# Third expert pair of layer 0 in other buffers, and cached memory keys woven into the prompt's memory attention

### Which function is being tuned?

```python
def memory_attention(q, mk, mv):
    logits = jnp.einsum('blhd,bmhd->bhlm', q, mk).astype(F32) * (q.shape[-1] ** -0.5)
    p = jax.nn.softmax(logits, axis=-1).astype(mv.dtype)
    return jnp.einsum('bhlm,bmhd->blhd', p, mv)
...
mem_out = memory_attention(mq, mem_k[l], mem_v[l])
mixed = jnp.concatenate([tok, mem_out], axis=-1) @ w_o[l]
x = layer_norm(DEEPNORM_ALPHA * x + mixed, ln1_g[l], ln1_b[l])
ffn = hierarchical_moe(x, w_group[l], b_group[l], w_route[l], b_route[l], w_up[l], w_down[l])
x = layer_norm(DEEPNORM_ALPHA * x + ffn, ln2_g[l], ln2_b[l])
...
# in hierarchical_moe, for the experts of a group:
up = jnp.einsum('td,edf->tef', t, w_up[g])
gate, val = jnp.split(up, 2, axis=-1)
hid = jax.nn.silu(gate) * val * comb[:, g, :, None]
out = out + jnp.einsum('tef,efd->td', hid, w_down[g])
```

### What was edited?

In layer 0, too, the third pair's first expert now has buffers of its own: up weights in the memory of the normalized columns, down weights in that of the norm parameters, whose load moves behind the third pair. The cached keys of two sequences are turned and copied in each step of the prompt's loop, each into a place of its own; the batches of `keep_clock` in these stages go. ScalarE rounds all output weights behind that loop, and the projection waits for them slice by slice. The samples' turned weights and values go between halves of the first projection tiles. In layer 1 the cached keys and output weights are requested at an earlier semaphore.

```diff
+        WU_NEXT, WD_NEXT = view(x_cols_t, 0, KD, 512), [view(ln_t, 0, 2, D), view(mem_kv_t, 0, 2, D)]
...
-        mkcT = view(work, 4096, 4, 2 * ML).rearrange("p b (a t) -> p b a t", a=2)
+        mkcT = [view(t, o, 2, ML) for t, o in [(big, 9216 + 512 * k) for k in range(6)] + [(ring, 8480), (work, 7168)]]
...
-                    sp.wait_ge(S("tok_done"), 2)
+                    sp.wait_ge(S("fs_pv"), DB // 2)
                 else:
...
+                    sp.wait_ge(S("fs_pv"), DB // 2)
+                    sp.wait_ge(S("tk_cp"), 2 * NT + FH // 2)
                 for b in range(DB):
                     sp.dma_start(mkc[:, b], cache_mem_k[l, b].rearrange("(t p) h d -> p t (h d)", p=P)) \
...
-                sp.dma_start(to_up, w_up[1].rearrange("g e (p k) f -> p (g e) k f", p=P)[:, 4 + j]).then_inc(S("third_in"), 16)
+            def third_pair(l, to_up, to_down, j):
+                sp.dma_start(to_up, w_up[l].rearrange("g e (p k) f -> p (g e) k f", p=P)[:, 4 + j]).then_inc(S("third_in"), 16)
                 if j:
-                    up_weights(1, 4, 0, (0,))
-                    sp.wait_ge(S("down_done"), PAIRS + 1)
-                sp.dma_start(to_down, w_down[1].rearrange("g e (p k) f -> p (g e) k f", p=P)[:, 4 + j]) \
+                    up_weights(l, 4, 0, (0,))
+                    sp.wait_ge(S("down_done"), PAIRS * l + 1)
+                sp.dma_start(to_down, w_down[l].rearrange("g e (p k) f -> p (g e) k f", p=P)[:, 4 + j]) \
                     .then_inc(S("third_in"), 16)
-            def next_experts_of_layer_1():
-                sp.wait_ge(S("small_out"), 96)
-                third_pair(WU_NEXT, WD_NEXT, 0)
-                ln_params(3)
-                sp.wait_ge(S("up_done"), PAIRS + 1)
-                third_pair(WU[1], WD[1], 1)
-                down_weights(1, 8, 0)
-                sp.wait_ge(S("up_done"), PAIRS + 2)
-                up_weights(1, 3, 1)
-                sp.wait_ge(S("down_done"), PAIRS + 2)
+            def next_experts(l):
+                s = PAIRS * l
+                if l:
+                    sp.wait_ge(S("small_out"), 96)
+                third_pair(l, WU_NEXT, WD_NEXT[l], 0)
+                if l:
+                    ln_params(3)
+                sp.wait_ge(S("up_done"), s + 1)
+                third_pair(l, WU[1], WD[1], 1)
+                down_weights(l, 8, 0)
+                sp.wait_ge(S("up_done"), s + 2)
+                up_weights(l, 3, 1)
+                sp.wait_ge(S("down_done"), s + 2)
                 for b in (2, 3):
-                    down_weights(1, 4 + b, b)
-                sp.wait_ge(S("up_done"), PAIRS + 3)
-                up_weights(1, 4, 0, (1,))
-                sp.wait_ge(S("down_done"), PAIRS + 3)
-                down_weights(1, 9, 1)
-                sp.wait_ge(S("up_done"), PAIRS + 4)
-                up_weights(1, 5, 1)
-                sp.wait_ge(S("down_done"), PAIRS + 4)
+                    down_weights(l, 4 + b, b)
+                sp.wait_ge(S("up_done"), s + 3)
+                up_weights(l, 4, 0, (1,))
+                sp.wait_ge(S("down_done"), s + 3)
+                down_weights(l, 9, 1)
+                if l == 0:
+                    ln_params(1)
+                sp.wait_ge(S("up_done"), s + 4)
+                up_weights(l, 5, 1)
+                sp.wait_ge(S("down_done"), s + 4)
                 for b in (2, 3):
-                    down_weights(1, 8 + b, b)
+                    down_weights(l, 8 + b, b)
...
                     down_weights(l, b, b)
-                if l == 0:
-                    ln_params(1)
-                else:
-                    next_experts_of_layer_1()
-                with sp.Fori(1 if l == 0 else 3, NE // 4) as r:
+                next_experts(l)
...
-            def mem_prompt_attention(l):
-                n0 = ST * l
+            def mem_attention(l):
...
                         if n0 + i:
...
-                for s in range(ST + 2):
-                    if 2 <= s < ST:
-                        mem_logits(l, s)
-                    if 1 <= s <= ST:
-                        turn(s - 1)
-                    if s >= 2:
-                        values(s - 2)
-            def mem_sample_attention(l):
-                n0 = DB * l
-                def turn(b):
-                    if n0 + b >= 2:
-                        pe.wait_ge(S("mk_cp"), n0 + b - 1)
+                def keys(b):
+                    if k0 + b:
+                        pe.wait_ge(S("mk_cp"), k0 + b)
                     for a in range(2):
                         for m in range(2):
                             o = P * (2 * a + m)
-                            last = tr(bank(2 + b % 2, o, o + P), mkc[:, b, m, P * a:P * a + P], ident)
+                            last = tr(bank(7, o, o + P), mkc[:, b, m, P * a:P * a + P], ident)
                     last.then_inc(S("mk_tr"), 1)
-                pe.wait_ge(S("mk_in"), 16 * DB * (l + 1))
-                pe.wait_ge(S("qmb"), l + 1)
-                turn(0)
-                turn(1)
-                for c in range(DB // 2):
-                    if c + 1 < DB // 2:
-                        turn(2 * c + 2)
-                        turn(2 * c + 3)
-                    if c == 0:
-                        keep_clock(7, 3)
-                    pe.wait_ge(S("mk_cp"), n0 + 2 * c + 2)
+                def sample_logits(c):
+                    pe.wait_ge(S("mk_cp"), k0 + 2 * c + 2)
                     for a in range(2):
                         for b in (2 * c, 2 * c + 1):
                             rr = (32 * (b % 4), 32 * (b % 4) + 32)
-                            last = mm(bank(b // 4, 0, ML, rows=rr), qmb[:, a, 16 * b:16 * b + 32], mkcT[:, b % 4, a, :],
+                            last = mm(bank(b // 4, 0, ML, rows=rr), qmb[:, a, 16 * b:16 * b + 32], mkcT[b][:, a, :],
                                       start=(a == 0), stop=(a == 1), skip_group_check=True)
                     last.then_inc(S("ms_l"), 1)
-                keep_clock(7, 2)
+                for i in range(ST):
+                    turn(i)
+                    if i + 2 < ST:
+                        mem_logits(l, i + 2)
+                    if i == 0:
+                        pe.wait_ge(S("mk_in"), 16 * DB * (l + 1))
+                        pe.wait_ge(S("qmb"), l + 1)
+                    keys(2 * i)
+                    if i == ST - 1:
+                        sample_logits(0)
+                        sample_logits(1)
+                    values(i)
+                    keys(2 * i + 1)
+                sample_logits(2)
+                sample_logits(3)
+            def sample_weights_turned(l):
...
                         o = P * (2 * g + m)
                         last = tr(bank(2, o, o + P), mexp[:, g, P * m:P * m + P], ident)
...
                     for k in range(KD):
+                        if j == 10 * l:
+                            pe.wait_ge(S("wo_lo"), KD * l + k + 1)
...
-                pe.wait_ge(S("wo_lo"), KD * (l + 1))
                 pe.wait_ge(S("mp_ev"), ST * (l + 1))
-                project_tile(l, 0)
+                project_tile(l, 0, (0,))
+                sample_weights_turned(l)
+                project_tile(l, 0, (1,))
+                sample_values(l)
+                pe.wait_ge(S("mk_cp"), DB * (l + 1))
+                project_tile(l, 1, (0,))
                 mem_sample_columns(l)
                 pe.wait_ge(S("route_in"), 16 * 7 * (l + 1))
-                project_tile(l, 1)
+                project_tile(l, 1, (1,))
...
+                    up[0], down[0] = WU_NEXT, WD_NEXT[l]
...
@@ -1115,19 +1122,14 @@
...
@@ -1673,13 +1673,6 @@
                     k = slice(4 * half, 4 * half + 4)
                     af(w_r(m)[:, k, :], w_raw(m)[:, k, :], ACT.Copy).then_inc(S("w_r"), 1)
-            def output_weights_ready(l):
-                act.wait_ge(S("wo_in"), 32 * (l + 1))
-                act.wait_ge(S("tok_done"), l + 1)
-                act.wait_ge(S("rs_out"), 16)
-                if l:
-                    act.wait_ge(S("kv_out"), 64)
             def round_weights(k0, k1):
                 for k in range(k0, k1):
...
@@ -1716,51 +1709,54 @@
                     .then_inc(S("ln_sd"), 1)
             def mem_prompt(l):
-                n0 = ST * l
-                for s in range(ST + 2):
-                    if s < ST:
-                        act.wait_ge(S("mp_m"), n0 + s + 1)
-                        if n0 + s >= 2:
-                            act.wait_ge(S("mp_t"), 2 * (n0 + s - 1))
-                        for q in range(MH):
-                            last = af(mpr[:, s % 2, q, :], bank(2 * (s % 2) + q // 2, ML * (q % 2), ML * (q % 2) + ML),
-                                      ACT.Exp, bias=nmx2[:, s % 2, q:q + 1], accum_out=esum2[:, s % 2, q:q + 1])
-                        last.then_inc(S("mp_e"), 1)
-                    if 1 <= s <= ST:
-                        i = s - 1
-                        act.wait_ge(S("mp_t"), 2 * (n0 + i) + 1)
```

(134 more changed lines are left out.)

### What did one profiled run look like?

One profiled execution on the slowest core, in us unless ns is written; L12 is line 12 of the kernel. 1 busy time (PEld: TensorE's weight loads), 2 busy tenths in 40 slices (PEclk: granted clock), 3 DMA queues, 4 the chain that ended last, 5 costly groups with the idle time before them and its releaser, 6 DMA issues.

```text
span 1400.8 us, 17798 instructions
## 1 busy us (share of the span) xinstructions
PE 1209.1 (86%) x7095; PEld 788.3 (56%) x7095; DVE 472.6 (34%) x1000; ACT 377.8 (27%) x781; POOL 115.2 (8%) x138
## 2 busy tenths in 40 slices
PE   7999998899888777778999988899899799877784
PEld 6999987568633233223779975563486543323231
DVE  2652117646630000001931109535456500000006
ACT  4022325631111111111333317622511122111114
POOL 0000013000011111100200120000000111111100
PEclk9999999999789999999999988989999599999997
DMA  8122222801689999995421407253402999999943
GB/s 323 49 103 91 92 75 102 275 1 46 265 342 425 426 425 426 426 411 202 159 91 46 172 24 217 61 168 103 143 31 86 425 419 424 426 425 426 424 185 147
DMA packets 103168, 318.95 MB, mean 228 GB/s; under 512 B 23198, under 2 KB 56110, under 8 KB 78522
## 3 DMA queue, kind: packets, MB, share of 16 engines
q1 hardware_dynamic: 90154, 287.63, 52.9%
q0 software_dynamic: 12944, 30.36, 5.6%
HBM read 302.23 MB, written 31.44 MB: 238 GB/s over the span
## 4 chain that ended last, share of the span: by engine, by line
PE 53%; DMA 29%; DVE 10%; ACT 4%; SPq 2%; issue 2%; POOLq 0%; DVEq 0%; ACTq 0%; PEldq 0%
DMA weight_ring<-in_w_up_dram 23%; PE ps L829 9%; PE ps L831 9%; PE ps L830 9%; PE ps L1085 7%; PE ps L1105 2%; DMA work<-stream_rows,ints 2%; DVE work L2560 2%; DVE small L2566 1%; SPq L496 1%; PE ps L808 1%; DMA weight_ring<-in_w_o_dram 1%; DMA weight_ring<-in_w_kv_shared_dram 1%; PE ps L850 1%; PE ps L1605 1%
## 5 line engine op out<-in xcount | busy, mean ns | idle before, releaser
L2359 DVE TENSOR_TENSOR work<-ps,work 128x256 f32<-128x256 f32 x32 | 13.6, 424 | 432.6 <-ACT work L1792 432.6
L1085 PE MATMUL ps<-expert_weights,work 128*64 128x512 f32 x496 | 122.6, 627 | 34.7 <-DMA expert_weights<-in_w_up_dram 32.2
L1085 PE MATMUL ps<-weight_ring,work 128*64 128x512 f32 x512 | 121.0, 618 | 34.8 <-DMA weight_ring<-in_w_up_dram 34.8
L1085 PEld LDWEIGHTS ps<-weight_ring,work 128*64 128x64 f32 x512 | 40.3, 141 | 114.0 <-issue 83.0
L831 PE MATMUL ps<-mix_cols_r,weight_ring_r 128*128 128x272 f32 x352 | 101.6, 289 | 0.0
L1085 PEld LDWEIGHTS ps<-expert_weights,work 128*64 128x64 f32 x496 | 38.0, 143 | 112.3 <-issue 64.4
L830 PE MATMUL ps<-weight_ring_r,mix_cols_r 128*128 128x384 f32 x256 | 86.9, 339 | 0.0
L1792 ACT ACTIVATE work<-ps 128x256 f32<-128x256 f32 x32 | 12.3, 384 | 266.3 <-PE ps L1085 266.3
L1802 ACT ACTIVATE work<-ps,small 128x512 f32<-128x512 f32 x64 | 40.5, 683 | 124.6 <-PE ps L1105 121.2
L1105 PE MATMUL ps<-expert_weights,work 128*64 128x512 f32 x248 | 58.5, 597 | 10.6 <-DVE work L2361 6.1
L1105 PE MATMUL ps<-mix_cols,work 128*64 128x512 f32 x256 | 58.5, 597 | 9.2 <-DVE work L2361 7.3
(11 more groups left out here) (464 smaller groups left out, 2274.6 us busy)
## 6 DMA issues: line engine op xcount, KB each, us to landing
weight_ring<-in_w_up_dram SPq DMA_DIRECT2D x64, 1024.0 KB, 18.7
expert_weights<-in_w_up_dram SPq DMA_DIRECT2D x60, 1024.0 KB, 19.3
mix_cols<-in_w_down_dram SPq DMA_DIRECT2D x32, 1024.0 KB, 22.0
expert_weights<-in_w_down_dram SPq DMA_DIRECT2D x31, 1024.0 KB, 20.9
weight_ring<-in_w_in_a_dram SPq DMA_DIRECT2D x8, 1536.0 KB, 6.5
weight_ring<-in_w_o_dram SPq DMA_DIRECT2D x4, 2048.0 KB, 13.1
weight_ring<-in_w_kv_shared_dram SPq DMA_DIRECT2D x4, 1536.0 KB, 8.6
expert_weights<-expert_rows SPq DMA_DIRECT2D x6, 1024.0 KB, 8.2
```

Source lines behind the costliest of these rows:

```text
L1085: last = mm(bank(0, rows=(t.start, t.stop)), xgT[:, k, t], up[j][:, k, :], start=(k == 0), stop=(k == KD - 1))
```

### How long did it take before?

| what | value |
|---|---|
| median of 3 runs | 1407.54 us (1406.48 to 1409.63) |
| the profiled execution's own time | 1402.48 us |
| its span | 1400.8 us |
| TensorE busy | 1209.1 us, 86% |
| VectorE, ScalarE, GpSimd busy | 472.6, 377.8, 115.2 us |
| moved by DMA | 318.95 MB, mean 228 GB/s |
| chain that ended last | PE 53%, DMA 29%, DVE 10%, ACT 4% |

### What was predicted before the run?

It took the stage before projection as a chain of short steps between TensorE, ScalarE and VectorE, and layer 0's experts as bound by weight transfers. 12 + 12 + 7 = 31 us off 1407.5 us gave 1376 us, range 1363 to 1393 us.

### What happened to the run time?

New time over old: 0.986, so faster.

The changed kernel takes 1389.53 us (median of 4 runs, 1384.69 to 1395.8) against 1408.59 us before (4 runs): 19.1 us less, ratio 0.986, 95% interval 0.9815 to 0.9906. 31 us were predicted, with a range of 1363 to 1393 us that holds the measured time. The profiled execution took 1388.74 us and its span is 1387.1 us.

A forecast was written before the change was run, and what follows sets the result against it.

The forecast's parts named there:

- the weave of the key turns: Prompt's memory attention, both layers: key turns go into gaps of the prompt loop, so keys and prompt finish near 277 us.
- 12 us for each attention stage: Token mixing to projection, layers 0 and 1: about 15 us, less some for lost overlap, gives 12 us saved in each.
- an earlier end of the projection's first half: Layer 0's projection: first half, taken slice by slice, ends near 287 us against 305 us before, 18 us earlier.
- the samples' turns and values: Between projection halves: this work comes back there and costs about 2.5 us of the 18 us.
- lost overlap: Attention stages: a deduction that lowers the estimate from about 15 us to 12 us in each layer.
- rounding, remainders and matmuls of the eight slices: Ahead of the projection in layer 0: rounding and eight remainders, about 1 us each, first half ending near 287 us.
- 7 us for the experts: Layer 0's experts, bound by weight transfers: filled hole 5 us and steadier stream up to 4 us, 7 us together.
- The hole in the weight stream: Layer 0's experts: DMA busy 0.61 of the 13 us from 391 us; filling the hole gives 5 us.
- a stream as steady as layer 1's: Layer 0's experts: raising 0.97 and 406 GB/s to layer 1's 0.99 and 416 GB/s gives up to 4 us.
- The feared slower outcome: Both weaves: TensorE at half clock costs about 28 us more per layer against 15 gained, about 1425 us; slower chance 0.04.

### Why the prediction had the direction right and the size too large

The change moves the samples' key turns into the prompt's memory attention, projects slice by slice, and gives layer 0's experts an extra buffer. It made the kernel 19.1 us faster (1408.59 to 1389.53 us). 31 us were predicted, with a range that holds the measured time.

**The main cause is the weave of the key turns, and it was named rightly.** In layer 0 of the old kernel the first half of the first projection tile ended 27.7 us after the prompt's last values (304.8 - 277.1 us), since the samples' key turns, softmax and values stood between. In the changed kernel it ends 13.2 us after them (288.0 - 274.9 us). With the keys alone put back behind the prompt's loop, and all else as changed, the kernel took 1408.32 us against 1389.53 us: the whole gain went. The prompt's loop takes 20.94 us with the eight turns in it and 20.85 us without them. They fill time in which TensorE waits for ScalarE and VectorE, while behind the loop they stand in series, one each 1.80 us. So the gain needs the weave. How much of it the weave brings by itself was not separated from the new order of the samples' softmax and the projection, and the earlier requests for layer 1's cached keys and output weights were not tried alone.

**The turns also do the work of the clock-keeping matmuls.** With these matmuls, whose result nobody reads, alone removed from the old kernel it became slower, 1417.53 us, and the granted clock fell from 0.83, 1.00 and 1.00 to 0.59, 0.63 and 0.50 over the loop and the first key turns. In layer 0 of the woven kernel, which runs none of them there, the clock is 1.00 from 259 to 308 us; with the turns taken out of the loop it was 0.76 in the loop's later part and 0.50 behind it. The old matmuls were no waste; the change could drop them because useful turns took their place. The Trainium skill (page "TensorE: Matmul & The Clock Gate", Part 1) says that a gate passes half or all of the clock's pulses by how busy TensorE has lately been; the levels 0.50 and 1.00 agree.

**Projecting slice by slice pays in both layers.** With one wait for all eight slices instead, the kernel took 1398.24 us, 8.7 us more than the changed one, its attention stages were 5.2 and 6.2 us longer, and TensorE idled 9.98 us ahead of the projection. The gains of weave and slices cannot be added: undoing one lengthens the two stages by 21.5 us, undoing the other by 11.5 us, together far more than the 16.6 us that they gained.

**The failing terms: 12 us for each attention stage** (from the end of token mixing to the request for the expert weights). Layer 0's went from 111.63 to 104.14 us (7.5 us), layer 1's from 115.58 to 106.48 us (9.1 us). The prediction took 18 us from an earlier end of the projection's first half, gave 2.5 us back for the samples' turns and values, and took off 3 us more for lost overlap. In layer 0, on the old kernel's time axis (the changed one reached the stage 2.95 us earlier), the first half was to end at 287 us instead of 305 us. It ended at 288.0 + 2.95 = 291 us: 13.8 us and not 18 us. Two sizes were wrong. Keys and prompt were to be done near 277 us, but the old prompt alone was done at 277.1 us (the 274.9 us that the prediction read is the third tile's), so this left the keys no time; the last turn ended at 278.4 us, and the half clock at the loop's start cost 2.4 us on the way. And rounding, remainders and matmuls of the eight slices took 12.6 us from there and not 10 us: ScalarE first copies the last keys and rounds the first slice (1.6 us), and VectorE's first four remainders take 1.16 us each.

Back come the samples' turns and values, 0.44 + 1.90 us, as predicted. Then came what the prediction had not: the first tile's norm now waits for the samples' result. ScalarE rounds the third tile only when that result is copied, VectorE forms the remainder of that tile next, and the norm stands behind it in VectorE's program; the result itself now comes behind the second tile's first half. TensorE waits 2.1 us for the norm, and in layer 0 its next matmuls start 0.43 us apart instead of 0.23 us for 3 us: the same stretch takes 8.07 us there and 6.44 us in layer 1, 1.6 us more. So layer 0 gained 13.8 - 2.3 - 2.1 - 1.6 = 7.8 us by this sum, and layer 1, where the first half also ended 13.8 us earlier in its stage and the clock held, 13.8 - 2.3 - 2.1 = 9.4 us; 7.5 and 9.1 us were measured. With the samples' values moved ahead of the first tile's second half, and their result's turn ahead of the second tile, the stages took 101.34 and 104.77 us: 2.8 and 1.7 us of the gain had gone back through that wait. The prediction had asked when the projection starts, not what the norm behind it waits for.

**The other failing term: 7 us for the experts.** They took 289.92 us instead of 293.82 us, 3.9 us. The hole in the weight stream was read rightly: DMA had been idle for 0.39 of 13 us (5 us) ahead of the third pair's next requests, and is now busy 0.91 of the last 4 us ahead of them. The other 2 us, for a stream as steady as layer 1's, were never there to win. The prediction compared 0.97 and 406 GB/s in layer 0 with 0.99 and 416 GB/s in layer 1, but both windows reach past the end of their stream, the first one further. Up to that end the share was 1.01 at 425 GB/s in both layers of the old kernel, and in layer 0 of the changed one.

**The feared slower outcome came in part.** The prediction had a slower kernel if the clock fell to half in both weaves. It did fall at the start: 0.50 over the first 9.8 us in layer 0, where it had been 0.84. But it was back at 1.00 from 259 us on, so it cost 2.4 us in layer 0 and 3.0 us in layer 1 (the loops took 18.52 and 18.51 us with eight clock-keeping matmuls put back ahead of them, 20.94 and 21.50 us without) and not 28 us a layer.

### What carries over to other kernels?

Work that one engine does in series with another can be free when it is put into the waits of an existing loop, and if it is TensorE's it can also keep the clock, as here, so that matmuls run for the clock alone can go; without a replacement they cost less here than the low clock did. When a stage's start is moved ahead, follow each engine's program one stage further: a piece that was deferred to make room may be what the next stage's first instruction waits for. Value a hole in a transfer stream by its own length; before comparing averages of two stretches, see that neither reaches past the end of its stream.

### What did the runs show of the hardware that was not expected?

A wait of the same 2.1 us was followed by a lower clock of TensorE in one layer and not in the other: the granted clock was 0.72 from 308 to 314 us in layer 0, and 1.00 from 1020 to 1026 us in layer 1. The code that no kernel changed, between the experts of layer 0 and the attention of layer 1, took from 306.85 to 314.66 us in eight executions; in the changed kernel's profile the clock was 0.83 from 781.4 to 822.5 us, where the kernel before had 1.00. So a single span cannot judge a change of a few us, while a stage measured between fixed events can: layer 1's experts, which no kernel changed, took 280.62 to 280.96 us in all eight.
